# Gating expert outputs where they leave the banks, and summing the residual on TensorE

## What was changed

Result rows are multiplied by the prompt's `gt2` as VectorE takes both halves out of the banks; rows of sample tokens are multiplied by one there (`gate_rows` is `gt2` or ones, by row) and get their own gate later. There is one output buffer; the second one's place holds `gate_rows`. The prompt's `gt2` is loaded before the loop. After the loop the sample tile comes first. Prompt tiles have their residual rows added into the banks by matmuls with the identity, and the squares and the last scaling read the banks, in halves.

```diff
+TAIL = [4, 0, 1, 2, 3]
...
-        yo = [at(128, D), at(145, D)]
+        yo, gate_rows = at(128, D), at(145, D)
+        keep = at(100.5, PAIRS, 2)
...
-        gt2_p, gt2_s, fg = at(141, D), at(149, D, rows=NS_TOK), at(153, D)
+        gt2_p, gt2_s, fg = at(96, D), at(149, D, rows=NS_TOK), at(153, D)
...
             load(6)
+            sp.wait_ge(route_ready, 1)
+            sp.dma_start(gt2_p, mod_d[0:1, 3, :].partition_broadcast(P)).then_inc(gt2p_in, 16)
             load_rest(0)
-            sp.wait_ge(route_ready, 1)
...
-            sp.dma_start(gt2_p, mod_d[0:1, 3, :].partition_broadcast(P)).then_inc(gt2_in, 16)
             sp.dma_start(fg, t["final_g"]).then_inc(fg_in, 16)
             sp.wait_ge(x1_landed, passes * 64)
+            sp.sem_inc(x1_here, 1)
...
-            for i, (t0, n) in enumerate(TILES):
+            for i in TAIL:
+                t0, n = TILES[i]
...
-            for i, (t0, n) in enumerate(TILES):
-                pool.wait_ge(ss_x2, i + 1)
+            for q, i in enumerate(TAIL):
+                n = TILES[i][1]
+                pool.wait_ge(ss_x2, 2 * q + 1)
+                if i < 4:
+                    link(pool.tensor_tensor(ms[0:n, i:i + 1], ms_half[0:n, i, 0:1], ms_half[0:n, i, 1:2], ALU.add))
...
-            def y_half(p, c):
-                act.wait_ge(down_done, count(p, c + 1))
-                if c >= 2:
-                    act.wait_ge(scattered[c % 2], landed(p, c - 2))
-                copy(yo[c % 2][:, 0:512], banks[6][:, :]).then_inc(ya_ready, 1)
...
-                    y_half(p, c)
-            for i, (t0, n) in enumerate(TILES):
-                act.wait_ge(acc_ready, i + 1)
-                if i > 0:
-                    act.wait_ge(ss_x2, i)
-                nc.scalar.activation(junk[0:n, :], x1_back[i][0:n, :], ACT.Square, accum_out=ms[0:n, i:i + 1]).then_inc(ss_x2, 1)
+            act.wait_ge(acc_ready, 1)
+            nc.scalar.activation(junk[0:NS_TOK, :], x1_back[4][0:NS_TOK, :], ACT.Square,
+                                 accum_out=ms[0:NS_TOK, 4:5]).then_inc(ss_x2, 1)
+            for q in range(1, 5):
+                i = TAIL[q]
+                act.wait_ge(comb_full, q + 1)
+                for h in range(2):
+                    act.wait_ge(ss_x2, 2 * q - 1 + h)
+                    nc.scalar.activation(junk[:, 0:512], banks[2 * i + h][:, :], ACT.Square,
+                                         accum_out=ms_half[:, i, h:h + 1]).then_inc(ss_x2, 1)
...
+                V.tensor_scalar(keep[:, c, 0:1], idxf[:, 1:2], 2.0 * NP_TOK + 0.5, None, ALU.is_lt).then_inc(keep_ready, 1)
+                V.tensor_scalar(keep[:, c, 1:2], idxf[:, 1:2], 2.0 * NP_TOK + 0.5, None, ALU.is_ge).then_inc(keep_ready, 1)
+            def mix_gate(p, c):
+                dve.wait_ge(keep_ready, count(p, c, each=2) + 2)
+                if c >= 1:
+                    dve.wait_ge(yv_ready, count(p, c))
+                V.tensor_scalar(gate_rows, gt2_p, keep[:, c, 0:1], keep[:, c, 1:2], ALU.mult, ALU.add).then_inc(rows_mixed, 1)
...
-            def y_half(p, c):
+            def y_out_rows(p, c):
                 dve.wait_ge(down_done, count(p, c + 1))
-                if c >= 2:
-                    dve.wait_ge(scattered[c % 2], landed(p, c - 2))
-                V.tensor_copy(yo[c % 2][:, 512:1024], banks[7][:, :]).then_inc(yv_ready, 1)
+                dve.wait_ge(rows_mixed, count(p, c + 1))
+                if c >= 1:
+                    dve.wait_ge(scattered[(c - 1) % 2], landed(p, c - 1))
+                for h, ready in enumerate((ya_ready, yv_ready)):
+                    V.tensor_tensor(yo[:, 512 * h:512 * h + 512], banks[6 + h][:, :], gate_rows[:, 512 * h:512 * h + 512],
+                                    ALU.mult).then_inc(ready, 1)
+            dve.wait_ge(gt2p_in, 16)
             dve.sem_inc(pass_open, 1)
...
-                    y_half(p, c)
+                    mix_gate(p, c)
+                    y_out_rows(p, c)
...
-            def add_up(i):
-                rows = TILES[i][1]
-                gt = (gt2_p if i < 4 else gt2_s)[0:rows, :]
-                dve.wait_ge(comb_full, i + 1)
-                a_ = acc[i][0:rows, :]
+            dve.wait_ge(comb_full, 1)
+            for h in range(2):
+                V.tensor_tensor(acc[4][0:NS_TOK, 512 * h:512 * h + 512], banks[7][NS_TOK * h:NS_TOK * (h + 1), :],
+                                gt2_s[:, 512 * h:512 * h + 512], ALU.mult).then_inc(comb_free, 1)
+            dve.wait_ge(comb_free, 2)
+            V.tensor_tensor(x1_back[4][0:NS_TOK, :], x1_back[4][0:NS_TOK, :], acc[4][0:NS_TOK, :], ALU.add).then_inc(acc_ready, 1)
+            dve.wait_ge(rstd2_ready, 1)
+            V.scalar_tensor_tensor(out=x2[4][0:NS_TOK, :], in0=x1_back[4][0:NS_TOK, :], scalar=rstd[0:NS_TOK, 4:5],
+                                   in1=fg[0:NS_TOK, :], op0=ALU.mult, op1=ALU.mult).then_inc(y_ready, 1)
+            for q in range(1, 5):
+                i = TAIL[q]
+                dve.wait_ge(rstd2_ready, q + 1)
                 for h in range(2):
-                    src = banks[(2 * i + h) % 8][0:rows, :] if i < 4 else banks[0][rows * h:rows * (h + 1), :]
-                    V.tensor_tensor(a_[:, 512 * h:512 * h + 512], src, gt[:, 512 * h:512 * h + 512], ALU.mult).then_inc(comb_free, 1)
-                dve.wait_ge(comb_free, 2 * i + 2)
-                V.tensor_tensor(x1_back[i][0:rows, :], x1_back[i][0:rows, :], a_, ALU.add).then_inc(acc_ready, 1)
-            def finish(i):
-                rows = TILES[i][1]
-                dve.wait_ge(rstd2_ready, i + 1)
-                V.scalar_tensor_tensor(out=x2[i][0:rows, :], in0=x1_back[i][0:rows, :], scalar=rstd[0:rows, i:i + 1],
-                                       in1=fg[0:rows, :], op0=ALU.mult, op1=ALU.mult).then_inc(y_ready, 1)
-            for i in range(7):
-                if i < 5:
-                    add_up(i)
-                if i >= 2:
-                    finish(i - 2)
+                    V.scalar_tensor_tensor(out=x2[i][:, 512 * h:512 * h + 512], in0=banks[2 * i + h][:, :], scalar=rstd[:, i:i + 1],
+                                           in1=fg[:, 512 * h:512 * h + 512], op0=ALU.mult, op1=ALU.mult).then_inc(y_ready, 1)
...
-            keep_busy(banks[2], 9)
-            for i, (t0, rows) in enumerate(TILES):
+            keep_busy(banks[2], 4)
+            def residual(i, h):
+                mm(banks[2 * i + h][:, :], ident, x1_back[i][:, 512 * h:512 * h + 512], start=True, stop=False)
+            pe.wait_ge(x1_here, 1)
+            for i in range(3):
+                for h in range(2):
+                    residual(i, h)
+            for q, i in enumerate(TAIL):
+                rows = TILES[i][1]
                 pe.wait_ge(dg_ready, 2 * i + 2)
+                if i == 3:
+                    pe.wait_ge(comb_free, 2)
+                    for h in range(2):
+                        residual(i, h)
                 pe.wait_ge(y_in[i], 16)
-                if i == 4:
-                    pe.wait_ge(comb_free, 1)
                 for c in range(2):
                     for h in range(2):
-                        out = banks[(2 * i + h) % 8][0:rows, :] if i < 4 else banks[0][rows * h:rows * (h + 1), :]
-                        ins = mm(out, dg[i][c][0:rows, 0:rows], y01[i][0:rows, c, 512 * h:512 * h + 512], start=(c == 0), stop=(c == 1))
+                        out = banks[2 * i + h][:, :] if i < 4 else banks[7][rows * h:rows * (h + 1), :]
+                        ins = mm(out, dg[i][c][0:rows, 0:rows], y01[i][0:rows, c, 512 * h:512 * h + 512],
+                                 start=(i == 4 and c == 0), stop=(c == 1))
                 ins.then_inc(comb_full, 1)
```

More of the change, by code:

```diff
@@ L239, in build @@
         late_col = small[:, 104:120]
+        ms_half = small[:, 120:130].rearrange("p (i h) -> p i h", h=2)
         shift_col, scale_col = late_col[:, 0:KT], late_col[:, KT:2 * KT]
@@ L289, in build @@
         mask_b = at(97.5, 5, NE, dt=BF16)
-        posm = at(98, 5, NE)
+        posm = at(115.125, 5, NE)
         tri = at(113, P, dt=BF16)
@@ L293, in build @@
         iota = at(113.5, P)
-        vtok = at(99.75, 5, NE, 2, dt=BF16)
+        vtok = at(114.5, 5, NE, 2, dt=BF16)
         vt = at(114.1875, 5, 4)
@@ L368, in build @@
         y_in = [sem(f"y_in{i}") for i in range(5)]
+        keep_ready, rows_mixed, gt2p_in, x1_here = (sem(n) for n in ("keep_ready", "rows_mixed", "gt2p_in", "x1_here"))
         acc_ready, ss_x2, rstd2_ready = sem("acc_ready"), sem("ss_x2"), sem("rstd2_ready")
@@ L533, in store_y @@
                 t0, n = TILES[i]
-                sp.wait_ge(y_ready, i + 1)
+                sp.wait_ge(y_ready, 2 * TAIL.index(i) + 1)
                 dst = t["y_prompt"][t0:t0 + n, :] if i < 4 else t["y_sample"]
                 sp.dma_start(dst, x2[i][0:n, :]).then_inc(y_out, 16)
-            sp.dma_start(gt2_p, mod_d[0:1, 3, :].partition_broadcast(P)).then_inc(gt2_in, 16)
             sp.dma_start(fg, t["final_g"]).then_inc(fg_in, 16)
```

(20 more changed lines are left out.)

## The program it belongs to

```python
sh1, sc1, gt1, sh2, sc2, gt2 = jnp.split(mod[:, None, :], N_MOD, axis=-1)
...
h = _rmsnorm(x, norm2_g) * (1 + sc2) + sh2
x = x + gt2 * _moe(h, ...)          # _moe: sum over a token's 2 experts of w_k * expert(h)
...
y = x * lax.rsqrt(mean(x * x) + EPS) * final_norm_g
```

## The kernel as it stood

| | before |
|---|---|
| median of 3 runs | 595.85 us |
| profiled execution, own time | 595.67 us |
| its span | 593.9 us |
| TensorE busy | 521.3 us (88%) |
| VectorE busy | 269.4 us (45%) |
| ScalarE busy | 113.8 us (19%) |
| GpSimd busy | 85.8 us (14%) |

### Its profile

The page is one execution under the profiler, slowest core; times in us unless marked ns, Lnnn a source line. Parts: engine busy times, 40 slices in busy tenths (PEclk is TensorE's granted clock), DMA queues, the critical chain, the costliest instruction groups (busy, mean ns, idle before and its releaser), DMA issues.

```text
span 593.9 us, 8994 instructions
## 1 busy us (share of the span) xinstructions
PE 521.3 (88%) x3525; PEld 310.4 (52%) x3525; DVE 269.4 (45%) x617; ACT 113.8 (19%) x216; POOL 85.8 (14%) x123
## 2 busy tenths in 40 slices
PE   0899999999999999999985899999999787678890
PEld 0778888888888976445552433433333232223340
DVE  5586978895351412574565232223222122101265
ACT  6421470100000363312121111111111011101021
POOL 3000413000000530211141012111112011100011
PEclk9999999999999989999976999999999899999995
DMA  8999338854344779245599599999999999999653
GB/s 295 381 431 384 96 64 117 221 211 179 141 193 150 252 276 397 88 152 182 188 369 363 221 379 418 417 415 415 417 416 417 419 415 418 417 419 376 229 198 147
DMA packets 35626, 173.45 MB, mean 292 GB/s; under 512 B 6828, under 2 KB 9036, under 8 KB 23472
## 3 DMA queue, kind: packets, MB, share of 16 engines
q1 hardware_dynamic: 27744, 153.44, 66.7%
q0 software_dynamic: 7840, 19.43, 10.3%
HBM read 164.13 MB, written 15.41 MB: 302 GB/s over the span
## 4 chain that ended last, share of the span: by engine, by line
PE 60%; SPq 22%; DMA 6%; DVE 5%; ACT 2%; issue 2%; POOL 0%; DVEq 0%; ACTq 0%; POOLq 0%
PE bank L1577 20%; SPq L445 14%; PE bank L1765 9%; SPq L457 8%; PE bank L1888 6%; PE bank L1564 4%; DMA arena<-in_w_exp 4%; PE bank L1917 3%; PE bank L1756 3%; PE bank L1946 2%; PE bank L1813 2%; PE bank L1722 1%; PE bank L1716 1%; DMA arena<-in_x_prompt 1%; PE bank L1680 1%
## 5 line engine op out<-in xcount | busy, mean ns | idle before, releaser
L1888 PE MATMUL bank<-arena 128*64 128x512 f32 x512 | 114.1, 594 | 13.5 <-DMA arena<-in_w_exp 12.4
L1577 PE MATMUL bank<-arena 128*128 128x272 f32 x512 | 120.1, 394 | 0.9 <-ACT arena L730 0.9
L957 DVE TENSOR_TENSOR arena<-arena 128x16 f32<-128x16 f32 (+14 forms) x205 | 96.9, 473 | 27.1 <-ACT arena L822 15.0
L1577 PEld LDWEIGHTS bank<-arena 128*128 128x128 f32 x512 | 96.4, 190 | 22.6 <-issue 3.3
L1888 PEld LDWEIGHTS bank<-arena 128*64 128x64 f32 x512 | 39.5, 137 | 85.6 <-issue 82.0
L1917 PE MATMUL bank<-arena 128*64 128x512 f32 x256 | 60.2, 612 | 13.6 <-DVE arena L1457 8.4
L1449 DVE TENSOR_TENSOR arena<-arena,bank 128x256 f32<-128x256 f32 x16 | 6.7, 421 | 111.2 <-ACT arena L912 111.2
L1765 PE MATMUL bank<-arena 128*128 128x512 f32 x128 | 56.7, 596 | 0.0
L671 POOL DMA_INDIRECT expert_rows<-arena x16 | 16.2, 1011 | 192.0 <-DVE arena L1465 177.8
L1917 PEld LDWEIGHTS bank<-arena 128*64 128x64 f32 x256 | 18.6, 139 | 44.9 <-issue 34.2
L1765 PEld LDWEIGHTS bank<-arena 128*128 128x128 f32 x128 | 23.8, 190 | 27.7 <-issue 27.4
(11 more groups left out here) (202 smaller groups left out, 495.7 us busy)
## 6 DMA issues: line engine op xcount, KB each, us to landing
arena<-in_w_exp SPq DMA_DIRECT2D x64, 1024.0 KB, 22.5
arena<-in_w_exp SPq DMA_DIRECT2D x64, 512.0 KB, 19.6
arena<-in_w_ada SPq DMA_DIRECT2D x6, 2048.0 KB, 14.9
arena<-in_w_ada SPq DMA_DIRECT2D x12, 1024.0 KB, 8.8
arena<-in_w_in SPq DMA_DIRECT2D x4, 2048.0 KB, 22.4
arena<-in_w_out SPq DMA_DIRECT2D x2, 2048.0 KB, 9.0
arena<-expert_rows SPq DMA_DIRECT2D x4, 1024.0 KB, 8.6
arena<-in_x_prompt SPq DMA_DIRECT2D x4, 512.0 KB, 5.3
```

The source lines that it names most:

```text
L957: link(V.tensor_tensor(out, a, b, op))
L1577: ins = mm(bk[:, 0:HTOK], w[:, k, P * f:P * (f + 1)], hT[:, k, HTOK * h:HTOK * (h + 1)], start=(k == 0), stop=(k == KT - 1))
L1888: ins = mm(out[CAP * e:CAP * (e + 1), :], x[:, 4 * h + kk, CAP * e:CAP * (e + 1)], slot[(2 * c + e) % NSLOT][h][:, kk, :], start=(h == 0 a ...
```

## A guess before measuring

The weight stream was taken to set the expert loop's time, so a late start is paid at its end. From 595.85 us, plus 7.6 for the late opening, less 3.0 at the end: about 600.5 us, range 597.0 to 603.5.

## Measured

The kernel now needs 0.77% more time.

| | before | after |
|---|---|---|
| median | 596.66 us (5 runs, 594.69 to 597.17) | 600.77 us (5 runs, 600.52 to 601.9) |
| ratio to before, 95% interval | | 1.0077 (1.0046 to 1.0107) |
| span of the profiled execution | 593.9 us | 600.0 us |
| VectorE busy | 269.4 us | 284.6 us |
| ScalarE busy | 113.8 us | 105.1 us |

A forecast was written before the change was run, and what follows sets the result against it.

The forecast's parts named there:

- The gate queues behind weights and lands near 324.8 us: Before the expert loop: the 512 KB gate load queues behind expert 6, so the loop opens some 7.6 us later.
- A late opening is paid in full at the end: Expert loop: a weight stream started later ends later, so none of the 7.6 us is won back.
- The single output buffer is free, and both halves on VectorE cost 0.6 us after the last pair: Loop and its end: the buffer has most of a pair's time to drain; two gated halves in a row add 0.6 us.
- The tail gives 3.0 us back: After the loop: the reordered last stage and final store give a net gain of 3.0 us, the 0.6 us loss included.
- matmul records: TensorE after the loop: records run at 0.44 us as before, so TensorE ends near 580.4 us.
- the end of the last scaling: Last tile: square to end of scaling takes 4.5 us, 4.3 before; last rows ready at 584.9 instead of 588.6 us.
- the last store: Kernel's end: the last store is 512 KB and lands in 2.6 us, allowed 0.7 us more than the small sample store.

## Review

### Why the prediction was right

The prediction was that the kernel gets slower, by 7.6 us at the loop's opening less 3.0 us at its end, 600.5 us in all. The measured time is 600.77 us. **The main cause is that VectorE waits for the prompt's gate before it opens the expert loop.** The load is issued when the routing is done and queues behind weights that are not yet needed: 10.9 us of waiting, and the loop opens 11.1 us after the routing, where it was 1.1 us. With that one wait moved to the first use of the gate, and all else of the change kept, the kernel took 593.5 us; with the early load and that wait alone put into the kernel before, it took 606.4 us, where the kernel before took 596.1 beside it.

- *The gate queues behind weights and lands near 324.8 us.* It landed at 326.0, 1.2 us later. That the queue makes it late was shown by issuing the gate ahead of the last 2 MB of weights, which SyncE issues too: its wait fell from 10.9 to 7.1 us. The Trainium skill, "DMA: Bandwidth & Descriptors", section "Queues, rings and completion order", says that each DMA engine takes the descriptors of one ring in their order; this run agrees, 10.9 against 7.1 us with the order alone changed.
- *A late opening is paid in full at the end.* Nearly: the loop opened 8.9 us later where 7.6 was foretold, and 0.7 us of that was won back ahead of the first refill, most of it because TensorE's filler took 4.8 us for 5.4; the forecast had said that nothing would be. Behind the refill the delay was paid in full: from the first refill to the last pair's matmuls it is 207.7 us before and after. The stream runs at 414 to 419 GB/s in that stretch, so there is no slack to take up a late start. Counted on traces, the last pair started 8.1 us late; the routing's own end, 1.1 us earlier in the profiled execution, is in that number.
- *The single output buffer is free, and both halves on VectorE cost 0.6 us after the last pair.* Between first refill and last pair nothing was lost. From the last pair's first matmuls to the issue of its scatter it was 14.3 us and is 15.0, so 0.7.
- *The tail gives 3.0 us back.* It gave 2.0 on the traces (53.0 to 51.0 us from the last pair's matmuls to the end). This term was mis-sized. TensorE ended 41.8 us after the last pair's first matmuls, where the forecast had 39.5. Most of that is one step: matmul records were taken at the same pitch as before, 0.44 us, but in the first prompt tile the granted clock fell to 0.50 (1.2 GHz), and 24 records took 12.2 us, not 10.55. In the one trace with one filler matmul more the clock did not fall and they took 10.5 us. A late start of the sample tile, whose diagonal matrices became ready 0.7 us after TensorE, did some of the rest. On the other side, from TensorE's end to the end of the last scaling it took 4.1 us for 4.5 foretold, and the last store, of 512 KB instead of 128 KB, was charged 0.7 us and cost nothing: from the end of the last scaling to the end of the span it was 5.3 us before and 5.1 us after.

So the two errors, 0.5 us too little for the delay of the last pair and 1.0 us too much for the gain at the end, point the same way and come to 1.5 us on the traces (6.1 us between the spans, 4.6 foretold). The medians of all runs are 4.1 us apart, 0.5 less than foretold. That the forecast met the median within 0.3 us is partly luck: it started from a median of the kernel before that came out 0.8 us higher with more runs, and the runs of one kernel scatter by over 1 us.

The rest of the change may be worth having: without the wait at the opening it is at 0.9964 of the kernel before, with an interval of 0.9929 to 1.0000.

### What to carry to other kernels

A load that is needed late may still be made to gate an early step; put the wait where the data is read, and see what is in the queue ahead of the load when it is issued. Where a long stream is full from its first refill on, as it is here, whatever delays that refill is paid at the end of the stream, however much slack each engine shows inside the loop. And a stage that is reordered may be granted another clock than in the old trace, so its size by the old pitch is no more than an estimate.

### What the runs showed of the hardware

The granted clock did not answer to the length of a gap alone. In the kernel before, TensorE idled 2.23 us ahead of the last stage and the clock stayed at 1.00. In that kernel with the early gate added, it idled 2.13 us at the same place and the clock fell to 0.50 within about a microsecond of the next matmul; that cost 1.7 us. TensorE's instructions and one window of each, first of the kernel before and then with the early gate:

```profile
563.73 15.81 PE L1946 MATMUL bank<-arena 128*128 128x512 f32 x40 [2.23 <-DMA arena<-expert_rows]
565.00:566.00 1.00, 1.00 (x4) 0.43 (x3) 0.00 (x0) 0.00 (x0) 0.00 (x0) 1.00 1.05 442
```

```profile
571.45 17.50 PE L1948 MATMUL bank<-arena 128*128 128x512 f32 x40 [2.13 <-DMA arena<-expert_rows]
573.00:574.00 1.00, 1.00 (x2) 0.34 (x1) 0.00 (x0) 0.00 (x0) 0.00 (x0) 0.50 1.05 442
```

In the changed kernel gaps of 0.67 and 0.36 us on either side of eight small matmul records were followed by the same fall, and in the one trace without the first gap there was none. The Trainium skill, "TensorE: Matmul & The Clock Gate", section "What's actually happening", says that the gate follows activity in a window that runs freely; gaps of nearly one length with different outcomes agree with that, and what decided in each case was not isolated here.

The end of this queue was slow. In the last stretch ahead of the loop's opening in the changed kernel the DMA share was 0.76 from 322 to 324 us and 0.08 from 324 to 326 us, at 33 GB/s, and the gate counted as landed only at 326.0 us. In the run with one filler matmul more after the loop the share was 0.43 from 322 to 324 us and 0.04 from 324 to 325, and the wait ended at 325.2 us. The forecast, which took the time at which the DMA engines ran dry in the kernel before and set the bytes that go against the 512 KB that come, was 1.2 us early.
